# Attention bias as a factor on the exponentials, and masks as zeros

## The diff under test

The bias of prompt tiles is no longer added by a matmul (`ident` times `biasT`). The exponentials of the bias are made once, at the start, in `expB`; after ACT has taken the exponentials of a unit with kb 3 or 4, POOL multiplies the 128x512 tile with them in place. The masked half block of kb 0 and kb 4 is set to zero by a memset on DVE instead of a bias of -30000. For kb 4 the order is ACT, DVE, POOL. PE waits for the last of them before it multiplies with the values. The sample tile keeps its matmul.

```diff
+    biased, masked = {}, {}
+    for p, T in enumerate(tiles):
+        for u, unit in enumerate(units[p]):
+            if T["kind"] == "p" and unit[2] in (3, 4):
+                biased[p, u] = len(biased)
+            if T["kind"] == "p" and unit[2] in (0, 4):
+                masked[p, u] = len(masked)
...
-        biasT = sb("biasT", [128, 3, 8, 128], BF16)
+        biasT = sb("biasT", [128, 8, 128], BF16)
+        expB = sb("expB", [128, 2, 8, 128], BF16)
...
+                    if blk == 4:
+                        a.wait_ge(u_b, 2)
+                        for i in range(2):
+                            a.activation(out=expB[:, i, :, :], in_=B34[:, i, :, :], func=AF.Exp).then_inc(u_eb, 1)
...
@@ PE: scores
                     nk, kcol, qs, ncol = 128, ((4 * T["t"] + m - 4 + kb) % 8) * 128, slice(m * 128, (m + 1) * 128), 128
-                    kbi = {0: 0, 3: 1, 4: 2}.get(kb)
-                    bias = None if kbi is None else biasT[:, kbi, hg * 4:hg * 4 + 4, :]
+                    bias = None
...
@@ PE: values
-                wait_taken(pe, ("s", p, u))
+                if (p, u) in biased:
+                    pe.wait_ge(g_eb, biased[p, u] + 1)
+                elif (p, u) in masked:
+                    pe.wait_ge(d_mask, masked[p, u] + 1)
+                else:
+                    wait_taken(pe, ("s", p, u))
...
@@ DVE
+            def mask(p, u):
+
+                pu = pT[:, (UN[p] + u) % 4, :].rearrange("p (j q) -> p j q", j=4)
+                wait_taken(v, ("s", p, u))
+                pu = pu[0:64, :, 64:128] if units[p][u][2] == 0 else pu[64:128, :, 0:64]
+                v.memset(pu, 0.0).then_inc(d_mask, 1)
...
-                        elif kind == "att" and x[0]:
-                            for u in rounds[p][x[0] - 1]:
-                                finish(p, T, u)
+                        elif kind == "att":
+                            if x[0]:
+                                for u in rounds[p][x[0] - 1]:
+                                    finish(p, T, u)
+                            for u in rounds[p][x[0]]:
+                                if (p, u) in masked:
+                                    mask(p, u)
...
@@ POOL
+            def biases(p, u):
+
+                _, hg, kb, _, _ = units[p][u]
+                pu = pT[:, (UN[p] + u) % 4, :].rearrange("p (j q) -> p j q", j=4)
+                if kb == 3:
+                    wait_taken(g, ("s", p, u))
+                    g.tensor_tensor(out=pu, in0=pu, in1=expB[:, 0, hg * 4:hg * 4 + 4, :], op=ALU.mult).then_inc(g_eb, 1)
+                elif kb == 4:
+                    g.wait_ge(d_mask, masked[p, u] + 1)
+                    g.tensor_tensor(out=pu, in0=pu, in1=expB[:, 1, hg * 4:hg * 4 + 4, :], op=ALU.mult).then_inc(g_eb, 1)
...
-                        elif kind == "att" and T["kind"] == "s":
+                        elif kind == "att":
                             for u in rounds[p][x[0]]:
-                                if units[p][u][0] < NS:
+                                if (p, u) in biased:
+                                    biases(p, u)
+                                elif T["kind"] == "s" and units[p][u][0] < NS:
                                     clear(p, u)
```

More of the change, by code:

```diff
@@ L342, in build @@
             u_stg, u_wsc = [sem("u_stg0"), sem("u_stg1")], [sem("u_wsc0"), sem("u_wsc1")]
-            u_gst, u_mask, u_bn, u_id, u_half, u_lam, u_ext, u_b, u_cvt_act, u_cvt_dve = (
-                sem("u_" + n) for n in ("gst", "mask", "bn", "id", "half", "lam", "ext", "b", "cvt_act", "cvt_dve"))
+            u_gst, u_bn, u_id, u_half, u_lam, u_ext, u_b, u_cvt_act, u_cvt_dve, u_eb = (
+                sem("u_" + n) for n in ("gst", "bn", "id", "half", "lam", "ext", "b", "cvt_act", "cvt_dve", "eb"))
             n_stg = [0, 0]
@@ L471, in _ @@
                 g.memset(upre[:], 0.0).then_inc(u_half, 1)
[L472 to L476, removed]
                 for blk in range(NBLK):
@@ L496, in _ @@
                                     in1=CBH.unsqueeze(2).to_broadcast([128, 8, 128]), op=ALU.subtract).then_inc(u_b, 1)
-                    v.wait_ge(u_b, 2 * i + 1)
-                    v.tensor_scalar(out=biasT[:, 1 + i, :, :], in0=B34[:, i, :, :], scalar1=8.0, scalar2=None,
-                                    op0=ALU.mult).then_inc(u_b, 1)
                 v.tensor_tensor(out=BNf[:], in0=BNf[:], in1=CBH[0:64, :].unsqueeze(2).to_broadcast([64, 8, 64]),
                                 op=ALU.subtract).then_inc(u_b, 1)
-                v.wait_ge(u_b, 5)
+                v.wait_ge(u_b, 3)
+                v.tensor_scalar(out=biasT[:], in0=B34[:, 0, :, :], scalar1=8.0, scalar2=None, op0=ALU.mult).then_inc(u_b, 1)
                 v.tensor_scalar(out=biasN[:], in0=BNf[:], scalar1=8.0, scalar2=None, op0=ALU.mult).then_inc(u_b, 1)
@@ L547, in build @@
             sem("a_" + n) for n in ("sq1", "ucb", "gsq", "e1", "e2", "tg", "sqrt", "sqA", "sq2", "tanh", "sq3", "cv"))
-        d_xs1, d_cv, d_iu, d_gl, d_b, d_scan, d_yl, d_rc, d_fin, d_ssl, d_yab, d_xs2, d_y, d_ck = (
-            sem("d_" + n) for n in ("xs1", "conv", "iu", "gl", "b", "scan", "yl", "rc", "fin", "ssl", "yab", "xs2", "y", "ck"))
-        g_t1, g_r1, g_hist, g_g1, g_g2, g_hp, g_y2, g_rl, g_sql, g_ta, g_sa, g_sca, g_t2, g_r2, g_t3, g_r3, g_z, g_hl = (
+        d_xs1, d_cv, d_iu, d_gl, d_b, d_scan, d_yl, d_rc, d_fin, d_ssl, d_yab, d_xs2, d_y, d_ck, d_mask = (
+            sem("d_" + n) for n in ("xs1", "conv", "iu", "gl", "b", "scan", "yl", "rc", "fin", "ssl", "yab", "xs2", "y", "ck", "mask"))
+        g_t1, g_r1, g_hist, g_g1, g_g2, g_hp, g_y2, g_rl, g_sql, g_ta, g_sa, g_sca, g_t2, g_r2, g_t3, g_r3, g_z, g_eb, g_hl = (
             sem("g_" + n) for n in ("t1", "r1", "hist", "g1", "g2", "hp", "y2", "rl", "sql", "ta", "sa", "sca", "t2",
-                                    "r2", "t3", "r3", "z", "hl"))
+                                    "r2", "t3", "r3", "z", "eb", "hl"))
         uv = lambda T, c: upre[:, c, 0:T["nseg"] * (3 + T["L"])].rearrange("p (s l) -> p s l", s=T["nseg"])
@@ L706, in scores @@
                     nk, kcol, qs, ncol = 128, ((4 * T["t"] + m - 4 + kb) % 8) * 128, slice(m * 128, (m + 1) * 128), 128
-                    kbi = {0: 0, 3: 1, 4: 2}.get(kb)
-                    bias = None if kbi is None else biasT[:, kbi, hg * 4:hg * 4 + 4, :]
+                    bias = None
                 elif m < NS:
                     nk, kcol, qs, ncol = 128, kb * 128, slice(m * 16, m * 16 + 16), 16
-                    bias = biasT[:, 1, hg * 4:hg * 4 + 4, 0:16] if kb == 3 else None
+                    bias = biasT[:, hg * 4:hg * 4 + 4, 0:16] if kb == 3 else None
                 else:
```

## The program it belongs to

```python
CHUNK, LEFT_CHUNKS, HEAD_DIM, MAX_REL = 64, 8, 64, 128   # 8 heads, SEQ = 2048
BAND = (LEFT_CHUNKS + 1) * CHUNK
    dist = jnp.arange(CHUNK)[:, None] + pad - jnp.arange(BAND)[None, :]
    bias = table[:, jnp.clip(dist, -MAX_REL, MAX_REL) + MAX_REL]
    ...
    # for each chunk of 64 queries, over its own chunk and the 8 before it
    s = jnp.einsum('bqhd,bkhd->bhqk', qb, kb) * scale + bias
    s = jnp.where(valid[None, None, None, :], s, -1e30)
    p = jax.nn.softmax(s, axis=-1)
    return jnp.einsum('bhqk,bkhd->bqhd', p, vb)
```

## Baseline

| | before |
|---|---|
| median of 3 runs | 3831.42 us (3825.52 to 3864.11) |
| the profiled execution: time, span of its slowest core | 3842.33 us, 3840.8 us |
| PE matmul busy | 3148.0 us, 82% |
| ACT busy | 1589.0 us, 41% |
| DVE busy | 1516.5 us, 39% |
| POOL busy | 651.2 us, 17% |
| chain that ended last, by engine | PE 56%, DMA 13%, DVE 7%, issue 6%, ACT 4% |
| of it PE psM L722 (bias) | 2% |

### One profiled run, no edit

How to read it: one execution, slowest core, us unless ns; L and a number is a source line. 1 busy time by engine, 2 the same in 40 slices (tenths; PEclk the granted TensorE clock), 3 DMA queues, 4 the chain that set the end, 5 groups by cost and what they waited for, 6 DMA issues and landing times.

```text
span 3840.8 us, 58671 instructions; the slowest of 8 cores (3755.5 to 3840.8 us)
## 1 busy us (share of the span) xinstructions
PE 3148.0 (82%) x18394; PEld 1547.2 (40%) x18394; DVE 1516.5 (39%) x2362; ACT 1589.0 (41%) x2764; POOL 651.2 (17%) x1220
## 2 busy tenths in 40 slices
PE   0003799998999999988999999969999999878435
PEld 0001344443444454534444545434444444344213
DVE  1113353534353535343454444433545454423102
ACT  1224463635343545445353535353626363532211
POOL 1001121212121212121121212121212121211111
PEclk9999899999999999999999999989999999989767
DMA  6996345459664535376636363795454535858996
GB/s 162 302 289 213 97 131 156 149 155 129 116 195 129 184 120 183 120 177 92 195 113 200 102 200 102 191 107 165 150 182 127 176 123 180 97 93 210 100 70 209
DMA packets 205583, 594.37 MB, mean 155 GB/s; under 512 B 37912, under 2 KB 62496, under 8 KB 202216
## 3 DMA queue, kind: packets, MB, share of 16 engines
q1 hardware_dynamic: 187688, 522.38, 55.1%
q0 software_dynamic: 17600, 68.24, 5.7%
HBM read 522.30 MB, written 70.86 MB: 154 GB/s over the span
## 4 chain that ended last, share of the span: by engine, by line
PE 56%; DMA 13%; DVE 7%; issue 6%; ACT 4%; another core or an unknown queue 4%; POOL 2%; SPq 1%; DVEq 0%; ACTq 0%; POOLq 0%
PE psF L634 16%; PE psF L650 15%; PE psM L668 6%; PE psM L785 6%; DMA mw<-wsc 4%; PE psM L680 3%; DMA fw<-wsc 3%; PE psM L718 3%; DMA y_prompt<-X 2%; DMA X<-x_prompt 2%; DVE tmp L1079 2%; PE psO L745 2%; PE psM L722 2%; PE psM L617 1%
## 5 line engine op out<-in xcount | busy, mean ns | idle before, releaser
L634 PE MATMUL psF<-ffnT,fw 128*128 128x512 bf16 (+1 forms) x5984 | 1335.1, 374 | 60.3 <-DMA fw<-wsc 48.5
L634 PEld LDWEIGHTS psF<-ffnT,fw 128*128 128x128 bf16 x5984 | 565.5, 100 | 697.1 <-issue 92.6
L650 PE MATMUL psF<-fw,hT 128*128 128x512 bf16 (+1 forms) x2860 | 664.4, 384 | 5.1 <-DMA fw<-wsc 5.0
L668 PE MATMUL psM<-actT,mw 128*128 128x512 bf16 (+1 forms) x2176 | 499.8, 374 | 51.1 <-DMA mw<-wsc 41.9
L617 PE MATMUL psM<-ident,xsb 128*128 128x128 bf16 (+1 forms) x1104 | 86.9, 224 | 419.7 <-DVE xsb L1055 353.2
L951 ACT ACTIVATE pT<-psM 128x512 bf16<-128x512 f32 x560 | 299.5, 598 | 296.6 <-PE psM L722 262.6
L650 PEld LDWEIGHTS psF<-fw,hT 128*128 128x128 bf16 (+1 forms) x2860 | 278.9, 99 | 328.3 <-issue 21.8
L826 ACT ACTIVATE scr<-psF 128x512 f32<-128x512 f32 (+1 forms) x374 | 213.6, 571 | 419.4 <-PE psF L634 415.5
L1037 DVE SCALAR_TENSOR_TENSOR hT<-scr,psF 128x512 bf16<-128x512 f32 (+1 forms) x374 | 246.9, 660 | 299.4 <-PE psF L634 253.2
L1033 DVE SCALAR_TENSOR_TENSOR scr<-scr,psF 128x512 f32<-128x512 f32 (+1 forms) x374 | 245.3, 656 | 243.8 <-ACT scr L826 243.6
L668 PEld LDWEIGHTS psM<-actT,mw 128*128 128x128 bf16 x2176 | 207.4, 99 | 307.7 <-issue 74.6
(11 more groups left out here) (132 smaller groups left out, 3132.4 us busy)
## 6 DMA issues: line engine op xcount, KB each, us to landing
fw<-wsc SPq DMA_DIRECT2D x544, 512.0 KB
mw<-wsc SPq DMA_DIRECT2D x248, 512.0 KB, 5.3
X<-x_prompt SPq DMA_DIRECT2D x64, 512.0 KB, 8.0
y_prompt<-X POOLq DMA_DIRECT2D x64, 512.0 KB, 7.0
wsc<-hT POOLq DMA_DIRECT2D x24, 1024.0 KB, 10.8
X<-w_in SPq DMA_DIRECT2D x6, 2048.0 KB, 18.0
X<-w_gate SPq DMA_DIRECT2D x11, 1024.0 KB, 13.2
X<-w_up SPq DMA_DIRECT2D x11, 1024.0 KB, 18.3
```

The source lines that it names most:

```text
L634: i = pe.matmul(psF[t][:, TS], lhsT=wv[:, s % 2, k, :], rhs=ffnT[:, k, TS], start=(k == 0), stop=(k == 7))
L650: i = pe.matmul(psF[t][0:nr, :], lhsT=hT[:, kf, b * 128:b * 128 + nr], rhs=wv[:, kf % 4, :], start=(kf == 0), stop=(kf == NF - 1))
L668: i = pe.matmul(psM[t][:, TS], lhsT=wv[:, m % 2, k, :], rhs=actT[:, k, TS], start=(k == 0), stop=(k == 7))
```

## On the chip

Change in run time: +2.5%.

The changed kernel takes 3921.48 us (median of 9 runs, 3883.97 to 4238.03) where the kernel before, run beside it, takes 3828.47 us (10 runs): ratio 1.0247, 95% interval 1.0192 to 1.0301. It is slower by about 2.5%.

The account below looks back on a forecast made before the run. PE, dense in the attention slots, was taken to bound the kernel: -74 saved, +74 full tiles, +17 first tiles, +5 output scale = +22 us, less some overlap with weight waits, giving 3845 us, between 3800 and 3885.

Parts of the forecast that it names:

- the saving: PE in the attention slots: 344 bias matmuls of 0.216 us leave PE's own path, 74 us, 5.2 us in a full tile.
- the chain and its wait: Between exponentials and values: products end at 2.0 and 3.1 us, PE arrives at about 1.9, waits 1.2 to 1.4 us.
- five wait, about 6.2 us a tile: Full tile's eight kb 3, kb 4 rounds: a projection covers three, five wait; twelve full tiles lose 74 us.
- the four shorter first tiles about 4.2 us each: First tiles of the sequences: waits for products cost about 4.2 us in each of four, 17 us together.
- the first output scale some 5 us: POOL's queue: the first output scale now stands behind the products, which adds some 5 us to the kernel.
- part of the loss falls where PE waits for weights: PE's waits for weight loads: they absorb part of the lost time, so some is taken off the +22 us sum.

## Looking back

### Why the prediction was wrong

It gave 3845 us, between 3800 and 3885, with 55% for no change and 28% for slower by over 1%. Measured were 3921 us, 2.5% slower.

**The main cause.** The bias products on POOL make the way from score to value longer than the one slot that PE has work for, and in these slots PE's time is the kernel's. On the slowest core PE was idle for 122 us (85.4 + 36.7) before the values, waiting for products. With the products left out and all else kept, the kernel took 3739 us (mean of four cores of one chip); with them, and with one step of the recurrence moved behind them, which leaves the tiles as long as in the changed kernel, it took 3838, that is 99 us more. In a full tile the products are 8.1 of the 10.6 us that were gained. With the same products but PE coming for them one slot later, and the attention four slots later, behind the recurrence, the kernel ended at 0.9948 of the time before.

**Right: the saving.** The step was 344 matmuls x 0.216 us = 74 us. In a full tile the 24 matmuls are missing with exactly their 5.2 us.

**Right: the chain and its wait.** The step was: two exponentials, two products in a row, values about 1.2 to 1.4 us late. In the four rounds that nothing else disturbs PE waits 1.19, 0.87, 1.33 and 1.43 us. The product, taken as 1.10 us, takes 1.15 at the median. The Trainium skill's page "GPSIMD Engine Reference" (3.1 Elementwise) gives about 2.6 cycles an element with two inputs, an estimate of 1.11 us for 512 elements at its 1.2 GHz; the trace's 1.15 agrees. In 4.1 that page of the Trainium skill sends elementwise work to VectorE, which no run here tried.

**Failed: "five wait, about 6.2 us a tile".** In a full tile PE takes the values of kb 3 and kb 4 in every second round, from the third to the seventeenth. The step priced five of these eight waits at equal length and took the other three as covered. It counted each engine as free when the attention came, and the mask as hidden. But steps of the recurrence stand ahead of the attention's in the queues of ACT, DVE and POOL. In the third round of a full tile, taken as covered, PE waits 1.45 us. There ACT has the recurrence's two square roots between two table loads; the second load, 1.28 us, stands ahead of its exponentials, as these lines of the changed kernel's timeline show (the scores end at 2390.37), and the second product takes 1.60 us beside a scan. In the fifth it waits 2.43 us, not 1.25: POOL comes to the products behind the recurrence's square, and DVE sets the mask behind a scan and the feed-forward. With the products left out 1.2 us of that wait stay, for the mask alone. With the attention four slots later both rounds shrank, to nothing and to 1.4 us. Moving POOL's square alone out of the way brought little (a full tile took 196.9 us against 197.4), as the mask was late too.

```profile
2387.22 1.28 ACT L938 ACT_TABLE_LOAD   x1
...
2388.52 1.15 ACT L938 ACTIVATE tmp<-tmp 128x512 f32<-128x512 f32 x2
...
2390.45 1.28 ACT L961 ACT_TABLE_LOAD   x1
2391.74 1.09 ACT L961 ACTIVATE pT<-psM 128x512 bf16<-128x512 f32 x2
...
2392.48 1.15 POOL L1320 TENSOR_TENSOR pT<-pT,expB 128x512 bf16<-128x512 bf16 x1 [16.61 <-ACT pT L961]
...
2395.34 0.29 PE L755 MATMUL psO<-vext,pT 128*128 128x65 bf16 x4 [1.23 <-POOL pT L1323]
```

**Failed: "the first output scale some 5 us" and no term for the clock.** The step put the first output scale late because it stands behind the products in POOL's queue. The transpose that needs it waits 0.76 us in each full tile, 12 us in 16 tiles, not 5; but with the products left out it waits 0.80 us all the same. So this wait does not hang on the products; what causes it stays open. The long waits bring PE's lower clock, for which the prediction had no term: 0.9 us in a full tile. The clock is low for 2.0 us of a full tile after the change and for 0.1 before, for none of it with the products left out, and for 0.1 with the products in place but no wait for them. Counted over the span, 243 feed-forward matmuls of a core run at 0.43 us after, 175 before: 68 x 0.211 = 14 us. The Trainium skill's page "TensorE: Matmul & The Clock Gate" (HAM oscillation) shows the half rate coming back behind each wait for DMA of some 3 to 5 us. The trace shows it behind two shorter pauses too: 0.55 of full clock for 3.75 us behind pauses of 1.3 and 0.8 us.

**Failed: the tiles without cover.** The step "the four shorter first tiles about 4.2 us each" comes to 1.2 us net, less the 3.0 us of 14 bias matmuls. Measured were 8.3 us net for three of them and 16.7 for the very first. That one has no feed-forward beside it, so almost the whole chain shows in every round. The products are not all of it: with them left out the very first tile took 149.6 us on cores 0 to 3 (162.2 in the changed kernel, 144.2 before) and the three others 183.8 (190.6 and 181.9).

**Not clear: part of the loss falls where PE waits for weights.** The last tile of each sequence takes 2.1 us less than before with the same waits for products in it, where other full tiles lose 5.3. That fits the step, but these tiles take 209 to 252 us from one to the next in both kernels, and the last one of the last sequence makes up all of the difference.

In sum a full tile was put at -5.2 + 6.2, near 0, and measured -5.2 + 10.6: the third round +1.45 where nothing was put, the fifth 1.2 more than its 1.25, the clock 0.9 and the transpose 0.8. What is still open: the full tile whose values wait for no product ended at 189.1 us, not at 187. Longer waits for feed-forward weights are little of it: summed over the full tiles of all cores they are 0.73 us a tile against 0.45 before. PE's idle time in such a tile is some 1.3 us longer than before, in six waits that grew by 0.1 to 0.4 us each; what lengthens them was not tested.

### What to carry to other kernels

When work moves off a busy engine, count the way from its producer to its consumer against the work that the consumer has in between, in every slot of the schedule and with what stands ahead in each engine's queue; an engine at 17% busy, as POOL was, is free on the average only. If the way is longer, give it another slot and the buffers for it before anything else. Taking the values one slot later, or the attention four slots later where the queues are free, did not help much alone (2.4 and 1.9 us of a full tile); together they gave 8.4: when one wait hides another, test the pair.

### What the hardware showed that was not expected

- Two pauses of PE of 1.3 and 0.8 us were followed by 3.75 us with a mean granted clock of 0.55. That makes a wait cost more than its length.
- POOL's product and DVE's scan slow each other: the product takes 1.60 us instead of 1.15 beside a scan, the scan 1.92 instead of 1.28. Over the span the 64 scans have a mean of 1694 ns after, 1446 before, and 1491 with the products left out. On all eight cores of the changed kernel each of the 196 scans with no POOL instruction beside it takes 1.28 us, as in the kernel before, and those beside a product 1.92 at the median; the 192 products beside a scan take 1.60 at the median, the other 1792 take 1.15. The Trainium skill's page "GPSIMD Engine Reference" (8. Key points) says that POOL shares its SBUF interfaces with VectorE and contends with instructions that have two SBUF inputs; the scan has two, and the traces agree. A product and a scan side by side, from the third round, then a scan of the next round with no POOL instruction beside it:

```profile
2393.60 1.60 POOL L1323 TENSOR_TENSOR pT<-pT,expB 128x512 bf16<-128x512 bf16 x1
...
2394.36 1.92 DVE L1114 TENSOR_TENSOR_SCAN tmp<-tmp,hprev 128x512 f32<-128x512 f32 x1 [0.17 <-DVE tmp L1109]
...
2399.04 1.28 DVE L1114 TENSOR_TENSOR_SCAN tmp<-tmp,hprev 128x512 f32<-128x512 f32 x1 [0.17 <-DVE tmp L1109]
```
